# Differential scores as one stacked fp32r pass, and the order of VectorE's maxima

**Profile.** How to read it: one execution, slowest core, us unless ns; L and a number is a source line. 1 busy time by engine, 2 the same in 40 slices (tenths; PEclk the granted TensorE clock), 3 DMA queues, 4 the chain that set the end, 5 groups by cost and what they waited for, 6 DMA issues and landing times.

```text
span 2051.9 us, 27752 instructions
## 1 busy us (share of the span) xinstructions
PE 1903.6 (93%) x8296; PEld 1259.2 (61%) x8297; DVE 1109.4 (54%) x1905; ACT 820.2 (40%) x1396; POOL 457.3 (22%) x395
## 2 busy tenths in 40 slices
PE   6999989997998999998998989999999999999991
PEld 3464647564564447886574446777776777777771
DVE  4794525234353215104331747777777777777764
ACT  3014323233354011215302125656665666666654
POOL 4600000101001221000003302333333343334330
PEclk9999999999999999999999999999999999999996
DMA  5310000000024003303202258989999999999975
GB/s 187 103 41 21 1 21 21 1 1 1 1 103 164 31 31 103 103 1 109 82 1 99 104 222 297 342 305 333 312 352 319 353 313 352 315 320 330 322 216 199
DMA packets 100731, 334.91 MB, mean 163 GB/s; under 512 B 20519, under 2 KB 50331, under 8 KB 75712
## 3 DMA queue, kind: packets, MB, share of 16 engines
q1 hardware_dynamic: 76592, 278.20, 36.1%
q0 software_dynamic: 21888, 51.58, 10.4%
q10 hardware_dynamic: 2192, 4.32, 0.5%
HBM read 301.38 MB, written 60.82 MB: 177 GB/s over the span
## 4 chain that ended last, share of the span: by engine, by line
PE 62%; DMA 23%; DVE 5%; ACT 5%; issue 4%; POOLq 0%; SPq 0%; POOL 0%; DVEq 0%; ACTq 0%
DMA acc<-arena,idx_out 22%; PE psum L832 14%; PE psum L1174 7%; PE psum L986 5%; PE psum L1194 4%; PE psum L1033 4%; PE psum L888 4%; PE psum L861 3%; PE psum L1084 3%; PE psum L920 3%; PE psum L805 3%; PE psum L1022 3%; PE psum L1063 2%; PE psum L1077 1%; PE psum L1161 1%
## 5 line engine op out<-in xcount | busy, mean ns | idle before, releaser
L1961 DVE TENSOR_TENSOR gu_lo<-gu_w,gu_hi 128x1024 fp32r<-128x1024 f32 x296 | 343.0, 1220 | 147.2 <-ACT gu_hi L1507 147.2
L1507 ACT CAST gu_hi<-gu_w 128x1024 fp32r<-128x1024 f32 x296 | 288.9, 1059 | 7.5 <-issue 7.5
L832 PE MATMUL psum<-arena 128*128 128x512 f32 (+1 forms) x640 | 281.7, 600 | 8.3 <-issue 3.2
L1194 PE MATMUL psum<-arena 128*128 128x512 f32 x592 | 273.7, 605 | 1.2 <-ACT arena L1534 1.2
L1174 PE MATMUL psum<-gu_hi,xgT_hi 128*128 128x512 f32 x592 | 237.7, 401 | 1.1 <-DVE xgT_lo L1951 1.1
L1174 PE MATMUL psum<-gu_hi,xgT_lo 128*128 128x512 f32 x592 | 231.7, 391 | 0.0
L1174 PE MATMUL psum<-gu_lo,xgT_hi 128*128 128x512 f32 x592 | 231.2, 391 | 0.0
L777 POOL DMA_INDIRECT acc<-arena,idx_out x74 | 131.1, 1772 | 395.3 <-DMA acc<-arena,idx_out 345.5
L832 PEld LDWEIGHTS psum<-arena 128*128 128x128 f32 (+1 forms) x640 | 119.9, 189 | 160.8 <-issue 158.3
L1541 ACT COPY arena<-psum 128x1024 f32<-128x1024 f32 x74 | 75.1, 1015 | 267.6 <-PE psum L1194 172.3
L1657 DVE TENSOR_REDUCE negm<-psum 128x1 f32<-128x256 f32 (+7 forms) x128 | 84.1, 672 | 176.6 <-PE psum L892 176.5
(11 more groups left out here) (270 smaller groups left out, 2832.3 us busy)
## 6 DMA issues: line engine op xcount, KB each, us to landing
gu_w<-in_exp_wg SPq DMA_DIRECT2D x65, 1024.0 KB, 8.2
gu_w<-in_exp_wu SPq DMA_DIRECT2D x65, 1024.0 KB, 8.7
arena<-in_exp_wd SPq DMA_DIRECT2D x65, 1024.0 KB, 9.5
h_res<-arena SPq DMA_DIRECT2D x16, 512.0 KB, 2.6
arena<-h_res SPq DMA_DIRECT2D x16, 512.0 KB, 7.4
arena<-in_xkv SPq DMA_DIRECT2D x8, 1024.0 KB, 7.6
arena<-in_w_in SPq DMA_DIRECT2D x12, 512.0 KB, 6.8
arena<-in_x SPq DMA_DIRECT2D x8, 512.0 KB, 7.2
```

Of the source, the lines that this page charges most:

```text
L832: mm = nc.tensor.matmul(dst[0:m, HALF * half:HALF * half + HALF], w[:, k, c0:c0 + m], hT[:, k, HALF * half:HALF * half + HALF], start=(k = ...
L1194: mm = nc.tensor.matmul(wide[1][:, HALF * c:HALF * c + HALF], hT_exp[:, b, k, :], wd_w[b][:, k, HALF * c:HALF * c + HALF], start=(k == 0), ...
L1507: nc.scalar.copy(gu_hi[b][:, q // 2, U * (q % 2):U * (q % 2) + U], gu_w[b][:, q // 2, U * (q % 2):U * (q % 2) + U]).then_inc(gu_rounded, 1)
L1961: nc.vector.tensor_tensor(gu_lo[b][:, q // 2, cols_q], gu_w[b][:, q // 2, cols_q], gu_hi[b][:, q // 2, cols_q].bitcast(F32), ALU.subtract) ...
```

**Timings so far.**

| what | us |
|---|---|
| median of three runs | 2053.88 |
| the profiled execution, time / span | 2053.66 / 2051.9 |
| TensorE busy in the whole span | 1903.6 (93%) |
| VectorE busy in the whole span | 1109.4 (54%) |
| stretch 143.0 to 170.5: TensorE busy / VectorE busy (10 operations) | 27.50 / 12.75 |
| stretch 170.5 to 190.0: granted clock | 0.82 |
| stretch 210.0 to 230.0: VectorE busy / granted clock | 15.98 / 1.00 |
| 170 to 760, VectorE waits for exponentials: differential, line 1674 (32 times) | 29.2 |
| the same, sliding window, line 1682 (30 times) | 25.9 |
| the same, forgetting, line 1684 (31 times) | 27.7 |

**Task.**

```python
def diff_attention(aq, ak, av, lq1, lk1, lq2, lk2, subln_g, lambda_init):
    b, s, _ = aq.shape
    q = aq.reshape(b, s, DIFF_HEADS, 2, DIFF_QK).transpose(3, 0, 2, 1, 4)
    k = ak.reshape(b, s, DIFF_HEADS, 2, DIFF_QK).transpose(3, 0, 2, 1, 4)
    ...
    def block(args):
        q1b, q2b, qchunk = args
        mask = kchunk[None, :] <= qchunk[:, None]
        s1 = jnp.einsum('bhqd,bhkd->bhqk', q1b, k1).astype(F32) * scale
        s2 = jnp.einsum('bhqd,bhkd->bhqk', q2b, k2).astype(F32) * scale
        p1 = jax.nn.softmax(jnp.where(mask, s1, -jnp.inf), axis=-1)
        p2 = jax.nn.softmax(jnp.where(mask, s2, -jnp.inf), axis=-1)
        return jnp.einsum('bhqk,bhkd->bhqd', (p1 - lam * p2).astype(v.dtype), v)
```

**Change tried.** Each projected q and k tile of the differential groups is rounded to fp32r by ScalarE (`qk_hi`) and VectorE subtracts to get the rest (`qk_lo`). GpSimd then issues 16 DMAs per tile, 64 in all, that build stacked operands: for each map q as hi, hi, lo, lo and k as hi, lo, hi, lo in the four blocks of 32 partitions. One fp32r matmul over 128 partitions replaces each fp32 matmul. `qk_hi` and `qk_lo` are single buffers, in the place of `gb`. ScalarE waits for each split before it goes on. The splits stand in VectorE's convolution taps, two of them behind the last tap. In all three attentions VectorE takes the first maximum of a step before it normalises the step in front.

```diff
...
                 RMS_OF[(s, m)] = n_max
                 n_max += 1
         SLOT_OF = {0: 0, 1: 1, 2: 0, 3: 1, 4: 0}
-        Q_ZEROED = {0: 1, 1: 2, 2: 3, 3: 4, 4: 5}
+        Q_ZEROED = {2: 1, 3: 2, 4: 3}
+
+        qk_hi = nc.alloc_sbuf_tensor_at("qk_hi", [P, S], F32R, offset=gb_at)
+        qk_lo = nc.alloc_sbuf_tensor_at("qk_lo", [P, S], F32R, offset=gb_at + 4 * U)
+        diff_q = [placed(f"diff_q{g}", (16 + 8 * g) * U, 4, S) for g in range(2)]
+        diff_k = [[placed(f"diff_k{g}{n}", ((20 + 8 * g, 12 + 2 * g)[n]) * U, 2, S) for n in range(2)]
+                  for g in range(2)]
+        QK_ORDER = [("q", 0), ("k", 0), ("q", 1), ("k", 1)]
+        SPREAD = 16 * 16
         Y_CHUNK = {"diff": 0, "swa": 4, "fox": 6}
         VAL = {"diff": V[0], "swa": V[1], "fox": V[0]}
...
                     nc.gpsimd.tensor_tensor(dst, dst, gb[:, U:2 * U], ALU.add).then_inc(res_ready, 1)
 
             residual(0, True)
-            nc.gpsimd.memset(qkv0[:, 0:4 * U], 0.0).then_inc(q_zeroed, 1)
-            nc.gpsimd.memset(qkv1[:, 0:4 * U], 0.0).then_inc(q_zeroed, 1)
 
             link(nc.gpsimd.memset(tri_ones, 1.0))
             select(tri_ones[:, 0:P], 0.0, [[1, P]], -1, ALU.is_ge).then_inc(consts_ready, 1)
+
+            def spread(what):
+
+                pool.wait_ge(qk_split, QK_ORDER.index(what) + 1)
+                for n in range(4):
+                    for r in range(4):
+                        lower = (r >= 2) if what[0] == "q" else (r % 2 == 1)
+                        dst = diff_q[what[1]][32 * r:32 * r + 32, n, :] if what[0] == "q" \
+                            else diff_k[what[1]][n // 2][32 * r:32 * r + 32, n % 2, :]
+                        pool.dma_start(dst, (qk_lo if lower else qk_hi)[32 * n:32 * n + 32, :]).then_inc(qk_spread, 16)
+
+            for what in QK_ORDER:
+                spread(what)
 
             for group, q in ((2, 4), (3, 4), (4, 2)):
                 prev = [s for s in range(NS) if STEPS[s][0] == group - 2]
...
                 pe.wait_ge(wide_read, GROUP_READY[group] + 1)
                 if kind == "fox":
                     pe.wait_ge(aug_ready, group - 2)
+                if kind == "diff":
+                    pe.wait_ge(qk_spread, 2 * SPREAD * (group + 1))
                 for m in range(2 if kind == "diff" else 1):
                     item = item_of[("s", s, m)]
                     pe.wait_ge(wide_read, item - 1)
                     dst = wide[item % 2]
                     if kind == "diff":
-                        q, k = Q[slot][:, 2 * parity + m, :], K[slot][:, 0, :]
+                        q, k = diff_q[group][:, 2 * parity + m, :], diff_k[group][parity][:, m, :]
                     elif kind == "swa":
                         q, k = Q[slot][:, 2 * pair + parity, :], K[slot][:, 0, :]
                     else:
...
                     last = nc.scalar.copy(z[:, n, PAD:PAD + S], src)
                 elif kind == "g":
                     last = nc.scalar.activation(sig[:, n, :], src, ACT.Sigmoid)
+                elif what in QK_ORDER:
+                    j = QK_ORDER.index(what)
+                    act.wait_ge(res_ready, NT)
+                    if j:
+                        act.wait_ge(qk_spread, SPREAD * j)
+                    nc.scalar.mul(qk_hi[:, :], src, 32 ** -0.5 if kind == "q" else 1.0).then_inc(qk_rounded, 1)
+                    act.wait_ge(qk_split, j + 1)
+                    act.sem_inc(wide_read, 1)
+                    return
                 elif kind == "q":
                     act.wait_ge(q_zeroed, Q_ZEROED[group])
-                    if group < 2:
-                        for m in range(4):
-                            last = nc.scalar.mul(Q[slot][32 * m:32 * m + 32, m, :], src[32 * m:32 * m + 32, :],
-                                                 32 ** -0.5)
-                    else:
-                        for p in range(2):
-                            m = p if group > 2 else (n - 2) + 2 * p
-                            last = nc.scalar.mul(Q[slot][64 * p:64 * p + 64, m, :], src[64 * p:64 * p + 64, :],
-                                                 0.125)
+                    for p in range(2):
+                        m = p if group > 2 else (n - 2) + 2 * p
+                        last = nc.scalar.mul(Q[slot][64 * p:64 * p + 64, m, :], src[64 * p:64 * p + 64, :],
+                                             0.125)
                 elif kind == "k" and group > 2:
                     for p in range(2):
                         last = nc.scalar.copy(K[slot][64 * p:64 * p + 64, p, :], src[64 * p:64 * p + 64, :])
...
 
 
 
+            SPLIT_AFTER_TAP = (28, CONV_K + 6)
+
+            def split_scores(j):
+
+                what = QK_ORDER[j]
+                dve.wait_ge(qk_rounded, j + 1)
+                nc.vector.scalar_tensor_tensor(qk_lo[:, :], wide[item_of[what] % 2],
+                                               32 ** -0.5 if what[0] == "q" else 1.0, qk_hi[:, :].bitcast(F32),
+                                               ALU.mult, ALU.subtract).then_inc(qk_split, 1)
+
             for c in range(2):
                 link(nc.vector.memset(z[:, c, 0:PAD], 0.0))
                 dve.wait_ge(wide_read, item_of[("g", c)] + 1)
...
                                         ALU.mult).then_inc(glu_done, 1)
                 for n in range(CONV_K * c, CONV_K * c + CONV_K):
                     conv_tap(n)
-
-            def maxima(s):
+                    if n in SPLIT_AFTER_TAP:
+                        split_scores(SPLIT_AFTER_TAP.index(n))
+            for j in range(len(SPLIT_AFTER_TAP), len(QK_ORDER)):
+                split_scores(j)
+
+            def maxima(s, maps):
                 group, kind, pair, parity, tile = STEPS[s]
                 n = P * len(key_tiles(kind, tile))
-                for m in range(2 if kind == "diff" else 1):
+                for m in maps:
                     item = item_of[("s", s, m)]
                     dve.wait_ge(wide_full, item + 1)
                     made = nc.vector.tensor_reduce(negm[:, s % 2, m:m + 1], wide[item % 2][:, 0:n], AX.X, ALU.max,
...
                 if kind == "scores":
                     if what == FOX_LOG_AT:
                         fox_log()
+                    maxima(what, (0,))
                     if what:
                         normalise(what - 1)
-                    maxima(what)
+                    if STEPS[what][1] == "diff":
+                        maxima(what, (1,))
                     if what == FOX_LOG_AT + 1:
                         fox_log_end()
                     if what in AUGMENT_AT:
```

More of the change, by code:

```diff
@@ L195, in build @@
         w_ring = cut(N_W * W_SLOT).rearrange("p (n c) -> p n c", n=N_W)
+        gb_at = -(-nc.sbuf_base // 32) * 32
         gb = sb("gb", [P, 2 * U])
@@ L266, in build @@
         q_zeroed = sem("q_zeroed")
+        qk_rounded, qk_split, qk_spread = sem("qk_rounded"), sem("qk_split"), sem("qk_spread")
         dve_step = sem("dve_step")
```

**Forecast.** It took a loop through three engines (maxima, second exponential, normalising), not TensorE, to pace the differential steps. Minus 30 us from the attention steps plus 17 us for the start gave 2041 us, range 2022 to 2064.

**After the run.** Slower: a run takes 1.0% more time than it did.

The change made the kernel slower: 2074.38 us, median of four runs (2072.91 to 2075.03), against 2052.44 us for the kernel before in the same comparison (four runs, 2050.16 to 2056.42). The ratio is 1.0104, 95% interval 1.0086 to 1.0122: a small loss, but clear of the noise.

A forecast was written before the change was run, and what follows sets the result against it.

The forecast's parts named there:

- VectorE's wait for the exponential: Single-map steps: VectorE waits 25.9 and 27.7 us for exponentials; sliding-window steps should give 7 us, forgetting steps 4.
- a late normalising can hold the transposes: Sliding-window and forgetting steps: caveat to their 7 and 4 us, a late normalise can hold transposes after a projection; unsized.
- forecast to win 19 us: Differential steps: 0.7 us saved a step over eight tile sizes, 11 us for the first group and 8 for the second.
- the loop: Differential step, 896 keys: one maximum, some 1.2 us exponential with hand-over, 2.18 us normalising; 4.4 us instead of 5.55.
- some 2 us on the clock: Start of the attention stage: TensorE's clock, which fell to 0.82 there before, costs some 2 us more.
- stacked scores by themselves only make room on TensorE: Differential scores: two recorded fp32 passes become one fp32r pass, nearest row 391 ns at 512 columns; only room on TensorE.
- The late start: First exponential 13 to 16 us later, from 16 DMAs of the second q tile, their landing and two splits.
- 0.8 to 1.2 us a DMA: Start, GpSimd: estimated cost of each plain DMA, below the 1.77 us of an indirect one.
- The strongest way to the other side: Plain DMA costs GpSimd 1.8 us or more: start 40 us late, kernel 2064 us; slower overall given 0.25.

**Why the prediction was wrong.**

The forecast was 2041 us, 13 us under the 2053.88 us that were known; measured were 2074.38 us, 1.04% slower than the kernel before.

**The step that failed** was that in the sliding-window and forgetting steps, taking the maximum ahead of the normalising would use VectorE's wait for the exponential and give 7 and 4 us. These steps took 24.0 us longer in the two traces, and 20.6 us longer when the order was changed alone. With the order changed alone, and nothing stacked, the kernel took 2073.14 us (ratio 1.0098), and with the full change but the old order put back in these steps it took 2051.00 us (ratio 0.9984). So the new order in the single-map steps is the main cause of the slowdown. With the old order put back in the forgetting steps only it took 2055.00 us, so most of the loss lies in these. A maximum needs the scores of the next step; a normalising does not. VectorE took its operations in the order in which they are written: in one forgetting step the reciprocal started at 636.84 us, right behind the maximum, though its input was there at 633.24. So with the maximum in front, the normalising of a step waits until TensorE has made the next step's scores, and the transposes that TensorE does next wait for the normalising. At the same place before the change the normalising had started beside the scores; now it stands behind both the scores and a maximum that starts 1.15 us ahead of it, and TensorE waits 0.44 us with only 1.74 us of value products to fill the time. The step grew from 4.36 to 4.87 us. The forecast had seen that a late normalising can hold the transposes, but only behind a projection. It did so 45 times in the 64 single-map steps, for 28.9 us, against 5 times and 4.3 us before. VectorE's wait for the exponential was real, and it lay off the path: TensorE was busy for 87% of the time there and hardly ever waited for VectorE.

**The differential steps** were forecast to win 19 us and won 11.3 (5.2 and 6.1). The mechanism held: one maximum does run in the exponential's wait, and the step at 896 keys fell from 5.55 to 4.7 us, where 4.4 was forecast. The forecast left TensorE out of the loop, and the same ring closes in these steps as well: its transposes waited 7.6 us for the normalising in the two groups, against 0.8 us before. Another part went with the clock. The kernel with the old order in the forgetting steps only runs the same program in these two groups, and took 62.99 and 117.20 us for them at a granted clock of 0.91 and 0.99, where the full change took 65.41 and 119.19 us at 0.84 and 0.96. That is 4.4 us; no run changed the clock alone, so how the missing 7.7 us divide is not shown. The forecast had put some 2 us on the clock. From 182 to 197 us TensorE was granted 1.2 GHz (0.50), where before it had full speed. The windows view of that stretch, of the kernel before and of the kernel after:

```profile
182.00:197.00 15.00, 13.52 (x62) 7.18 (x61) 11.07 (x30) 7.12 (x22) 0.00 (x0) 1.00 0.01 1
```

```profile
182.00:197.00 15.00, 13.58 (x48) 8.80 (x48) 10.61 (x33) 7.47 (x25) 4.42 (x10) 0.50 0.51 111
```

TensorE is busy for 13.5 us of the 15 in both, once at 2.4 GHz and once at 1.2. Before it, in the kernel after, stood a wait of 5.90 us with two further waits of over a microsecond, and from 172 to 182 us TensorE was busy for 2.03 us at a mean granted clock of 0.73; before, it was busy for 8.31 us of the same ten, at 0.66, and was back at full speed behind them. The Trainium skill, TensorE: Matmul & The Clock Gate, section "What's actually happening", says that the engine is throttled by default and activity releases it; the fall behind these waits agrees with it. Why the clock stayed low for 15 us under that load is open.

**That stacked scores by themselves only make room on TensorE** held. Stacking alone, in the old order, made the kernel slower (2062.08 us, ratio 1.0046): group 0 took 70.60 us as before, because the loop of maxima, exponential and normalising sets the pace and not the scores, and 5.0 us were lost to the later start. The new order on plain scores lost 4.0 us in the differential stretches, where TensorE's transposes waited 8.3 us for the normalising, against 0.8 us before. Only together do the two halves win there.

**The late start** was forecast because the second k tile may be rounded only when the DMAs of the second q tile have landed. ScalarE did wait 16.32 us for them, so the mechanism was right, and its size was put too high. The forecast was 13 to 16 us; the first exponential came 6.9 us later (179.86 against 172.97). GpSimd was estimated at 0.8 to 1.2 us a DMA. The timeline of GpSimd in the kernel after, two lines of the second q tile, x2 being two DMAs:

```profile
163.64 0.98 POOL L711 DMA_DIRECT2D diff_q<-qk_hi  x2 [24.85 <-DVE qk_lo L1677]
...
170.37 1.04 POOL L711 DMA_DIRECT2D diff_q<-qk_lo  x2
```

A DMA costs it 0.48 us, so 16 are out in 7.8 us. What follows until 176.01 us is landing; the DMA view gives the size of each and the median us from issue to landing:

```profile
diff_q<-qk_hi POOLq DMA_DIRECT2D x16, 128.0 KB, 3.6
diff_q<-qk_lo POOLq DMA_DIRECT2D x16, 128.0 KB, 4.0
```

The Trainium skill, DMA: Bandwidth & Descriptors, section "Anatomy of one DMA — SWDGE (gpsimd) path", gives 2.0 us plus bytes at 436 GB/s for a DMA that GpSimd issues, an estimate of 2.3 us for these 128 KB; here, with one issued every 0.48 us, 3.6 and 4.0 us were measured, so the trace lies above that estimate. The strongest way to the other side that the forecast named, a DMA of 1.8 us or more on GpSimd, did not happen; the kernel came out slower by another way.

**What to carry to other kernels.**

On an engine whose operations run in the order in which they are written, an operation moved forward carries its own wait forward to all that stands behind it. Before moving one into another engine's shadow, write down what each of the two waits for: if the moved one needs the next step and the other does not, the move closes a ring, and its length (here transposes, scores, maximum, normalising) is the new least time of a step. An idle wait on an engine that nobody waits for is not time to be won; move only where the trace shows the chain running through it, as in the differential steps, and leave the order elsewhere: done so, the kernel was 0.16% faster than before, where the full change made it 1.04% slower.

**What the runs showed of the hardware that was not expected.**

- A plain DMA of 128 KB within on-chip memory occupied GpSimd for 0.48 us, the indirect one of the same kernel 1.75 us. The indirect one is no price for the plain one.
- An fp32r score matmul pair over 896 columns took 0.50 us from its start to the next matmul, the fp32 one 1.51 us, both at full clock.
- TensorE stayed at half clock from 182 to 197 us while it was busy for 13.58 of 15 us; with the fp32 scores, busy for 13.52 of 15 us, it was at full clock there.
